# ScalarE instead of GpSimd makes the high parts of the down projections' weight blocks in the MLP loop of pairs

**Profile.** One profiled execution on the slowest core, in us unless ns is written; L12 is line 12 of the kernel. 1 busy time (PEld: TensorE's weight loads), 2 busy tenths in 40 slices (PEclk: granted clock), 3 DMA queues, 4 the chain that ended last, 5 costly groups with the idle time before them and its releaser, 6 DMA issues.

```text
span 2292.5 us, 46652 instructions
## 1 busy us (share of the span) xinstructions
PE 2247.8 (98%) x18202; PEld 1876.1 (82%) x18202; DVE 1409.1 (61%) x1833; ACT 809.0 (35%) x1624; POOL 1265.1 (55%) x870
## 2 busy tenths in 40 slices
PE   8999999999999999999999999999999999999999
PEld 5876888688898877677889988888777778889897
DVE  8797333777655463896875564484056667765653
ACT  5553433334333222353433332111024542434241
POOL 4111001235887765675368877666645546188785
PEclk9999999999999999999999999999999999999999
DMA  4220000222233322111223333233321113223332
GB/s 153 93 92 29 3 3 21 92 92 92 92 107 103 101 92 83 55 39 50 98 92 101 102 99 101 92 101 129 101 74 47 38 38 101 92 93 105 102 95 91
DMA packets 50458, 188.45 MB, mean 82 GB/s; under 512 B 5616, under 2 KB 5744, under 8 KB 49808
## 3 DMA queue, kind: packets, MB, share of 16 engines
q1 hardware_dynamic: 49824, 183.37, 24.5%
q10 hardware_dynamic: 496, 3.12, 0.4%
HBM read 184.30 MB, written 2.10 MB: 81 GB/s over the span
## 4 chain that ended last, share of the span: by engine, by line
PE 91%; DVE 4%; POOL 2%; issue 2%; ACT 1%; DMA 0%; DVEq 0%; POOLq 0%; ACTq 0%; SPq 0%
PE ps L732 20%; PE ps L734 19%; PE ps L733 19%; PE ps L1186 5%; PE ps L1185 5%; PE ps L1184 5%; PE ps L1361 2%; PE ps L1376 2%; PE ps L940 2%; PE ps L950 1%; POOL wlo L521 1%; PE ps L1342 1%; PE ps L1343 1%; PE ps L745 1%; PE ps L948 1%
## 5 line engine op out<-in xcount | busy, mean ns | idle before, releaser
L521 POOL TENSOR_TENSOR wlo<-raw,whi 128x1024 fp32r<-128x1024 f32 (+1 forms) x227 | 531.0, 2339 | 36.7 <-DVE wlo L2736 20.3
L508 POOL TENSOR_SCALAR whi<-raw 128x1024 fp32r<-128x1024 f32 x162 | 182.5, 1126 | 385.3 <-PE ps L734 365.1
L569 POOL TENSOR_TENSOR FL<-SW,FH 128x512 fp32r<-128x512 f32 x144 | 206.4, 1435 | 189.4 <-ACT FH L1894 189.4
L732 PE MATMUL ps<-hidH,whi 128*128 128x512 f32 x768 | 299.3, 390 | 1.7 <-POOL wlo L521 1.7
L732 PE MATMUL ps<-HH,whi 128*128 128x512 f32 x736 | 299.5, 407 | 0.8 <-POOL wlo L521 0.7
L733 PE MATMUL ps<-hidL,whi 128*128 128x512 f32 x768 | 298.9, 389 | 0.0
L734 PE MATMUL ps<-hidH,wlo 128*128 128x512 f32 x768 | 298.8, 389 | 0.0
L734 PE MATMUL ps<-HH,wlo 128*128 128x512 f32 x736 | 288.7, 392 | 0.0
L733 PE MATMUL ps<-HL,whi 128*128 128x512 f32 x736 | 288.0, 391 | 0.0
L1184 PE MATMUL ps<-BH,FH 128*128 128x256 f32 x1008 | 285.5, 283 | 0.2
L1186 PE MATMUL ps<-BH,FL 128*128 128x256 f32 x1008 | 285.2, 283 | 0.0
(11 more groups left out here) (529 smaller groups left out, 4712.4 us busy)
## 6 DMA issues: line engine op xcount, KB each, us to landing
raw<-stream SPq DMA_DIRECT2D x336, 512.0 KB, 3.3
X<-xT SPq DMA_DIRECT2D x2, 1024.0 KB, 7.1
X<-xT SPq DMA_DIRECT2D x1, 2048.0 KB, 8.8
CW<-cmpw ACTq DMA_DIRECT2D x1, 2048.0 KB, 9.2
out<-X SPq DMA_DIRECT2D x4, 512.0 KB, 2.7
cst<-consts SPq DMA_DIRECT2D x1, 483.5 KB, 9.6
c2f<-consts ACTq DMA_DIRECT2D x1, 466.0 KB, 3.2
c2s<-consts ACTq DMA_DIRECT2D x1, 466.0 KB, 4.1
```

Of the source, the lines that this page charges most:

```text
L508: pool.tensor_scalar(hi, raw[:, j, :].rearrange("p (k m) -> p k m", k=DT), 1.0, 0.0, ALU.mult, ALU.add)\
L521: return pool.tensor_tensor(wlo[:, s, a:z, :], raw[:, j, a * P:z * P].rearrange("p (k m) -> p k m", k=z - a), whi[:, s, a:z, :].bitcast(F3 ...
L569: low = pool.tensor_tensor(FL[:, p, :, :], form_source(m, r, p), FH[:, p, :, :].bitcast(F32), ALU.subtract)
L732: pe.matmul(acc, whi[:, s, k, :], hi, start=start, stop=False)
```

**Old kernel.**

| | us |
|---|---|
| median of 3 runs | 2292.17 |
| lowest, highest run | 2291.01, 2297.41 |
| the profiled execution, time of the launch | 2294.35 |
| the same, from its first to its last instruction (span) | 2292.5 |
| TensorE busy | 2247.8 |
| VectorE busy | 1409.1 |
| GpSimd busy | 1265.1 |
| ScalarE busy | 809.0 |

**Computes.**

```
x = x + square(relu(norm(x) @ w_in)) @ w_out        # w_in 1024 x 4096, w_out 4096 x 1024
```

**Change tried.** In a turn's four down blocks the cast to `whi` moves from GpSimd's `split_down` to ScalarE, as a new function `down_high` that `turn_of_pairs` calls four times: block 0 behind the hidden casts of the turn's first pair, block 1 behind the squares of the second pair, blocks 2 and 3 at the end. Each waits for the split of the block before it, for TensorE to leave the place in `whi`, and for the load. GpSimd keeps the subtractions, which now wait for `hi_ready` from ScalarE, and loses eight `split_turn` increments a turn. The 2 that `form_lows` added to `hi_ready` for each pair is now a 4 that ScalarE adds once a turn, when all form low parts of the two pairs are there. Nothing else changes: same values, same buffers, same loads.

```diff
@@ form_lows and split_down, on GpSimd @@
                     low.then_inc(count("form_lo", 0)[0] if p < 5 else S("split_ready"), 1)
-                pool.sem_inc(S("hi_ready"), 2)
-
             def split_down(m, i, o):
 
                 b = START[f"mlp{m}"] + o + 16 * i
                 for j in range(4):
-                    slot, turn = (START[f"mlp{m}"] + o + j) % RAW, (START[f"mlp{m}"] + o + j) // RAW + 4 * i
-                    pool.wait_ge(S("blk"), b + j - (5 if j < 2 else 1))
-                    pool.sem_inc(S("split_turn"), 1)
-                    pool.wait_ge(S(f"raw_in{slot}"), (turn + 1) * 16)
-                    pool.sem_inc(S("split_turn"), 1)
-                    pool.tensor_scalar(whi[:, slot % SPL, :, :], raw[:, slot, :].rearrange("p (k m) -> p k m", k=DT), 1.0, 0.0, ALU.mult, ALU.add)\
-                        .then_inc(S("hi_ready"), 1)
+                    slot = (START[f"mlp{m}"] + o + j) % RAW
                     pool.wait_ge(S("hi_ready"), b + j + 1)
                     split_lo(slot, 0, DT).then_inc(S("split_ready"), 1)
@@ mlp, on ScalarE @@
+                def down_high(i, r, j):
+
+                    o = 16 if r == 0 else 24
+                    b, slot, turn = base + o + 16 * i, (base + o + j) % RAW, (base + o + j) // RAW + 4 * i
+                    if j == 0:
+                        act.wait_ge(S("split_ready"), b)
+                        act.sem_inc(S("hi_ready"), 4)
+                    else:
+                        act.wait_ge(S("split_ready"), b + j)
+                    act.wait_ge(S("blk"), b + j - (5 if j < 2 else 1))
+                    act.wait_ge(S(f"raw_in{slot}"), (turn + 1) * 16)
+                    act.activation(whi[:, slot % SPL, :, :], raw[:, slot, :].rearrange("p (k m) -> p k m", k=DT), ACT.Copy).then_inc(S("hi_ready"), 1)
@@ turn_of_pairs, on ScalarE @@
                     square(i, r, 1)
                     hidden_high(i, r, 0)
                     hidden_high(i, r, 1)
+                    down_high(i, r, 0)
                     first_quarter(i, n)
                     second_quarter(i, n)
                     second_tile(i, n)
                     square(i, n, 0)
                     square(i, n, 1)
+                    down_high(i, r, 1)
                     hidden_high(i, n, 0)
                     hidden_high(i, n, 1)
+                    down_high(i, r, 2)
+                    down_high(i, r, 3)
```

**Forecast.** TensorE, busy 98% of the span, was taken to bound the kernel. 15 steady turns at 0.55 us less 1.0 us in the first turns gave +7.25 us on 2292.17, so 2299.4 us, range 2294.5 to 2304.5.

**After the run.** The edit hardly moved the run time (+0.37%).

The changed kernel took 2301.67 us in the median of 5 runs (2299.81 to 2306.42), the kernel before 2291.82 us (5 runs, 2289.45 to 2297.41): a ratio of 1.0037, interval 1.0023 to 1.0052, or +9.85 us where +7.25 was forecast. The profiled execution is the slowest of the five, 2306.42 us, with a span of 2304.6.

What follows compares the result with a forecast made beforehand.

Steps and rivals of the forecast that it cites:

- What bounds it: Whole kernel: TensorE busy 98% of the span; steady turns have no idle time to win, only margins to lose.
- Cast 0, 2 and 3 at nothing: Casts for down blocks 0, 2 and 3 of a steady turn, moved to ScalarE, would cost nothing.
- Cast 1: Down block 1's cast starts behind the second pair's squares, making TensorE late: 0.55 us in each of 15 turns.
- 0.3 to 0.5 us of wait: Expected profile: TensorE waits this long for GpSimd's low part once in each of 15 turns, at the second down block.
- The first turns: First turn of each MLP: block 0's late low part comes about 0.33 us sooner, 3 x -0.33 = -1.0 us.
- near 0.2: Expected profile: the three waits at the first block of an MLP's loop fall from 0.55 to about this.
- The sum: Steady turns and first turns together: 15 x 0.55 - 1.0 = +7.25 us.
- A: Rival: block 1's chain still fits into block 0, so not slower; -1.0 us, 2291.2 us; chance 0.13.
- B: Rival: block 1's late low part meets VectorE's work, 0.33 us more a turn; +12.2 us, 2304.4 us; chance 0.06.
- C: Rival: ScalarE's waits for TensorE hold up the next pair's form casts; 5.4 us added, 2304.8 us; chance 0.03.

Runs made afterwards that it cites:

- experiment 2: Changed kernel with down block 1's cast back on GpSimd, the other three still on ScalarE; 2291.47 us, ratio 0.9994 to the kernel before.
- experiment 4: Changed kernel, all four casts on ScalarE, but block 1's cast moved ahead of second_tile and the two squares; 2292.48 us, ratio 1.0008 to the kernel before.
- experiment 7: Changed kernel with down block 1's low part made by VectorE instead of GpSimd; 2294.72 us, ratio 0.9996 to the kernel before.
- experiment 5: Changed kernel with down block 1's cast moved between the second pair's two squares; 2296.23 us, ratio 1.0011 to the kernel before.

**Why the prediction was right, step by step.**

**What bounds it: right.** Turns that are full of matmuls had margins and no gain. Experiments 2, 4 and 7, each with less work on GpSimd, are within the interval of the kernel before.

**Cast 0, 2 and 3 at nothing: right.** Experiment 2. Cast 0's low part starts 2.89 us before block 0 in the turn shown, where the text had 2.9 (602.2 against 605.08).

**Cast 1: the mechanism and the place right, the terms nearly.** Start 2.24 as said; the cast 1.04 (1.06 said), handover 0.08, low part 2.39 (2.41), end 5.75 (5.79). The handover to TensorE was 0.13 in the second and third MLP (5.88 or 5.89) and 0.05 in the first (5.80), and the restart cost 0.13 and not 0.10. So 0.55 a turn was 0.56 in ten turns and 0.46 in five: 7.9 us where 15 x 0.55 = 8.25 was said. Why the handover differs between the MLPs, the rows don't show. The sign "0.3 to 0.5 us of wait" holds by the starts (0.33 to 0.42), not by the profile's idle column, which has 0.17 and 0.25.

**The first turns: mis-sized.** The term -1.0 was -0.17. It rested on ScalarE starting cast 0 some 0.1 us after the last form low part. In the changed kernel that low part ended at 561.43 and the cast began at 561.70:

```profile
559.69 1.74 POOL L569 TENSOR_TENSOR FL<-raw,FH 128x512 fp32r<-128x512 f32 x1
```

```profile
561.70 1.06 ACT L1938 ACTIVATE whi<-raw 128x1024 fp32r<-128x1024 f32 x1 [2.38 <-POOL FL L569]
```

That is 0.27, and it gives back most of the 0.43 us that the shorter cast brings; in the second MLP it was 0.55 (1188.13 to 1188.68), more than all of it. Semaphore instructions that come behind the release are paid where the engine stands idle: the trace has ScalarE's increment at 561.47, a register instruction at 561.54, a wait at 561.62 and the cast at 561.70, one every 0.08 us. The three waits before cast 1, hidden behind running squares, cost nothing. The 0.55 is no accident of one run: it stands at the same place, the second MLP's first turn, in all six profiles with four casts on ScalarE, and is 0.28 in experiment 2, which has three. The extra time lies between the last of the semaphore and register instructions (1188.32) and the cast; the load had landed long before, and the cause is open. So the idle column at the three first blocks went from 0.55 to 0.40, 0.69 and 0.42, not to "near 0.2".

**The sum** of both, +7.7, is 0.5 above the +7.25 forecast: one term 0.35 too high, the other 0.8 too low. The two errors have opposite signs, so the sum is nearer than the worse of its terms, and that is luck. The first comparison's +9.85 is inside the stated range, the later +7.6 and +7.7 next to the number.

**The rivals.** A, that the chain still fits, was wrong by 0.33 to 0.42 us of start; experiment 5 shows how near it was, since with cast 1 one ScalarE instruction earlier block 1 started on time. B didn't decide: low part 1 took 2.39 and met VectorE's addition at 613.08 for its last 0.08 us. C didn't either: in the turn shown, the next pair's first form was ready at 624.82 (below) and the pair started 22.25 us after block 0, at 629.66, with 4.84 us to spare.

```profile
623.08 1.74 POOL L569 TENSOR_TENSOR FL<-SW,FH 128x512 fp32r<-128x512 f32 x1
```

**What to carry to other kernels.**

Work that moves from an idle engine to another idle engine is not free if it lands behind a wait: ask of each moved instruction not how long it takes but what stands ahead of it in the new engine's order, and what that is waiting for. Where a pipeline is full, cost such a move as a chain from the event to the deadline (here 5.75 and 0.05 to 0.13 against 5.47) and look for the place in the order where that engine already pauses; three instructions earlier the same move cost nothing. And relieving an engine whose results arrive in time need not gain anything: in experiment 4, 82 us less work on GpSimd brought none.

**What the runs showed of the hardware that was not expected.**

Where both read two operands from SBUF, GpSimd and VectorE took turns by whole instructions. In experiment 4, GpSimd's low part 2 and VectorE's two hidden low parts start together in each turn, and either may go first: VectorE in 10 of the 18 turns, GpSimd in 8. One turn, and the next:

```profile
609.39 2.95 POOL L521 TENSOR_TENSOR wlo<-raw,whi 128x1024 fp32r<-128x1024 f32 x1 [3.63 <-ACT whi L1938]
...
609.40 0.69 DVE L2606 TENSOR_TENSOR hidL<-sqrT,hidH 128x512 fp32r<-128x512 f32 x1
610.00 2.88 DVE L2606 TENSOR_TENSOR hidL<-sqrT,hidH 128x512 fp32r<-128x512 f32 x1
```

```profile
651.32 2.39 POOL L521 TENSOR_TENSOR wlo<-raw,whi 128x1024 fp32r<-128x1024 f32 x1 [3.54 <-ACT whi L1938]
...
651.34 2.92 DVE L2606 TENSOR_TENSOR hidL<-sqrT,hidH 128x512 fp32r<-128x512 f32 x1
```

In the first, VectorE's instruction takes 0.69 us, the time it has alone, GpSimd's is 0.56 longer than alone (2.39), and VectorE's second, at 610.00, ends at 612.88, some 0.5 behind GpSimd's end. In the second, GpSimd's takes 2.39 and VectorE's first ends at 654.26, again some 0.55 behind it. The longer VectorE's instruction still had to run when GpSimd's began, the longer GpSimd's became: with 0.49 us left (before) by 0.35, with 0.63 (the changed kernel's second and third MLP) by 0.49, with 0.70 (here) by 0.56, always 0.14 less. The Trainium skill (SBUF — State Buffer, Who interferes with whom) says that a VectorE instruction with two SBUF inputs contends with a GpSimd one that reads SBUF, that this contention is an exclusive lock, and that the order of issue decides who is blocked. These rows agree with the lock. On the order, the clear cases agree: in the changed kernel's 15 steady turns VectorE's instruction is shown 0.04 to 0.06 us earlier and went first, in experiment 2 it is shown 0.06 us later and GpSimd went first in all 18. In the two turns above GpSimd's start is the earlier one both times, by 0.01 and 0.02 us, so shown starts that near don't say who was first. What I wrote under rival B, that the 2.74 us of before speak against a full block, was a misreading: GpSimd waited only for what was left of VectorE's first instruction, and VectorE's second paid the rest (3.49 for two). Had low part 1 met such an instruction from its start, the price, by an estimate from the 0.56 above, could have been near 0.6 us a turn, not 0.33.

With its low part ready 0.23 us ahead, block 1 took 0.02 to 0.05 us more (experiment 5); with 0.40 us (the changed kernel's first turn) or 0.93 (experiment 7) it took its 5.44. Block 0, behind a pair, takes 5.47 with 0.25 us ahead (before) as with 0.49, so the 0.23 can't be made a rule. Why block 1 loses there, no run shows. And a wait of TensorE is shown shorter in the profile than it is: 0.17 us where the block began 0.33 late and lost 0.46 in all. The starts of the blocks, not the idle column, gave the right sum.
